# An encoder block on one core: the levels 0 to 5 of a gated recurrence multiplied and taken in pairs, in every second slot

### What is the reference?

```python
proj = h @ w_in
y_hg  = _hgrn2_branch(q, i, f_fw, f_bw, g, ...)   # 8 heads of 128 channels
y_mla = _mla_branch(...)                          # softmax(q k^T) v, 8 heads
y_mem = _memory_branch(...)                       # 4 heads
merged = sum of sigmoid(gate_b) * (y_b @ w_branch[b])
h = LN(ALPHA * h + merged @ w_o)
h = LN(ALPHA * h + (silu(h @ w_gate) * (h @ w_up)) @ w_down)

# the recurrence, for each head and each direction:
#   S_t = diag(f_t) S_{t-1} + k_t v_t^T ;   o_t = S_t^T q_t ;   k = 1 - f
```

### Which lines change?

Levels 0 and 1, 2 and 3, 4 and 5 are each multiplied in one go, in the slot in which the odd one of them was multiplied before; the even one is thus multiplied one slot later. VectorE takes both in the slot in which it took the odd one. `hg_make` and the packing stand where they stood, and no wait is added or removed in the code. Levels from 6 on (`s > HG_TILED`, which is 5) and steps 9 and 11 are unchanged.

```diff
@@ VectorE, slot(n) @@
                 now = hg_at(n, 2)
                 if now:
-                    hg_take(*now)
+                    p, s = now
+                    if s > HG_TILED:
+                        hg_take(p, s)
+                    elif s % 2:
+                        hg_take(p, s - 1)
+                        hg_take(p, s)
                 attention(n)
@@ TensorE, after(n) @@
                 now = hg_at(n, 1)
                 if now:
-                    hg_multiply(*now)
+                    p, s = now
+                    if s > HG_TILED:
+                        hg_multiply(p, s)
+                    elif s % 2:
+                        hg_multiply(p, s - 1)
+                        hg_multiply(p, s)
                 attention(n)
```

### What did one profiled run look like?

One profiled execution on the slowest core, in us unless ns is written; L12 is line 12 of the kernel. 1 busy time (PEld: TensorE's weight loads), 2 busy tenths in 40 slices (PEclk: granted clock), 3 DMA queues, 4 the chain that ended last, 5 costly groups with the idle time before them and its releaser, 6 DMA issues.

```text
span 1722.7 us, 20696 instructions
## 1 busy us (share of the span) xinstructions
PE 1711.1 (99%) x8868; PEld 1430.3 (83%) x8868; DVE 1186.9 (69%) x998; ACT 830.7 (48%) x680; POOL 93.2 (5%) x87
## 2 busy tenths in 40 slices
PE   9999999999999999999999999999999999999999
PEld 8888888888888888888888887888888888888886
DVE  5765655678675846444666778888889898865445
ACT  5455544454544445444444626455545545554332
POOL 0000002212131300000000000000000000000000
PEclk9999999999999999999999999999999999999999
DMA  9666655545444556756787939787878876978553
GB/s 345 246 250 209 211 194 196 171 164 189 166 160 172 186 193 225 266 180 228 256 270 232 407 122 308 226 254 217 276 234 256 245 251 161 269 244 305 195 194 124
DMA packets 121334, 387.44 MB, mean 225 GB/s; under 512 B 8608, under 2 KB 43808, under 8 KB 102688
## 3 DMA queue, kind: packets, MB, share of 16 engines
q1 hardware_dynamic: 112384, 364.56, 62.2%
q0 software_dynamic: 2720, 10.49, 3.3%
q10 hardware_dynamic: 6144, 11.14, 1.7%
HBM read 359.82 MB, written 25.69 MB: 224 GB/s over the span
## 4 chain that ended last, share of the span: by engine, by line
PE 94%; DMA 3%; DVE 2%; ACT 1%; issue 1%; SPq 0%; ACTq 0%
PE pair L1981 16%; PE pair L1983 16%; PE pair L1982 16%; PE pair L1955 8%; PE pair L1953 5%; PE pair L2260 4%; PE pair L2261 4%; PE pair L2262 4%; DMA raw<-in_stream 3%; PE side L2241 3%; PE side L2240 3%; PE side L2242 3%; PE pair L2240 1%; PE pair L2241 1%; PE pair L2242 1%; DVE weight_lo L1266 1%
## 5 line engine op out<-in xcount | busy, mean ns | idle before, releaser
L1266 DVE TENSOR_TENSOR weight_lo<-raw,weight_hi 128x2048 fp32r<-128x2048 f32 x213 | 490.5, 2304 | 365.0 <-ACT weight_hi L882 363.6
L882 ACT ACTIVATE weight_hi<-raw 128x2048 fp32r<-128x2048 f32 x213 | 408.2, 1916 | 534.3 <-DMA raw<-in_stream 534.1
L1981 PE MATMUL pair<-weight_hi,act_both 128*128 128x512 f32 x672 | 267.9, 399 | 2.0 <-DVE weight_lo L1266 2.0
L1983 PE MATMUL pair<-weight_hi,act_both 128*128 128x512 f32 x672 | 262.0, 390 | 0.0
L1982 PE MATMUL pair<-weight_lo,act_both 128*128 128x512 f32 x672 | 261.8, 390 | 0.0
L1955 PE MATMUL pair<-act_both,weight_hi 128*128 128x512 f32 x600 | 211.2, 394 | 0.0
L1166 ACT ACTIVATE part_hi<-part_raw 128x2048 fp32r<-128x2048 f32 x60 | 113.6, 1912 | 128.2 <-DVE part_raw L1735 53.3
L1953 PE MATMUL pair<-act_both,weight_lo 128*128 128x256 f32 x640 | 172.8, 280 | 0.0
L1715 DVE TENSOR_TENSOR part_lo<-part_raw,part_hi 128x2048 fp32r<-128x2048 f32 x60 | 136.6, 2284 | 40.7 <-ACT part_hi L1166 40.7
L1981 PEld LDWEIGHTS pair<-weight_hi,act_both 128*128 128x128 f32 x672 | 126.2, 188 | 29.2 <-issue 2.2
L1983 PEld LDWEIGHTS pair<-weight_hi,act_both 128*128 128x128 f32 x672 | 126.1, 188 | 26.7
(11 more groups left out here) (306 smaller groups left out, 2745.4 us busy)
## 6 DMA issues: line engine op xcount, KB each, us to landing
raw<-in_stream SPq DMA_DIRECT2D x259, 1024.0 KB, 5.3
part_raw<-in_stream SPq DMA_DIRECT2D x30, 1024.0 KB, 7.1
scratch<-spill ACTq DMA_DIRECT2D x40, 256.0 KB, 3.7
part_raw<-in_stream POOLq DMA_DIRECT2D x10, 1024.0 KB, 11.2
ln_rows<-in_ln_rows SPq DMA_DIRECT2D x6, 1024.0 KB, 9.4
gate<-scratch SPq DMA_DIRECT2D x12, 512.0 KB, 6.7
ff_scratch<-ff_blocks SPq DMA_DIRECT2D x11, 512.0 KB, 4.3
ff_land<-ff_scratch SPq DMA_DIRECT2D x44, 128.0 KB, 5.5
```

The lines of the kernel that those rows point to most:

```text
L882: act.activation(hi_of(n), raw_of(n), ACT.Copy).then_inc(extra_h if extra(n) else h_ready, 1)
L1266: dve.tensor_tensor(lo_of(n), raw_of(n), hi_of(n).bitcast(F32), ALU.subtract)\
L1981: pe.matmul(out, hi[:, k0 + k, tok], w_hi[:, k, :], start=first and k == 0, stop=False)
L1983: mm = pe.matmul(out, lo[:, k0 + k, tok], w_hi[:, k, :], start=False, stop=last and k == 3)
```

### How long did it take before?

| | |
|---|---|
| median of 3 runs | 1723.17 us (1722.96 to 1724.51) |
| the profiled execution: time, span | 1724.34 us, 1722.7 us |
| TensorE (PE) busy | 1711.1 us, 99% of the span |
| weight loads (PEld) busy | 1430.3 us, 83% |
| VectorE busy | 1186.9 us, 69% |
| ScalarE busy | 830.7 us, 48% |
| GpSimd busy | 93.2 us, 5% |
| chain that ended last, by engine | PE 94%, DMA 3%, DVE 2%, ACT 1%, issue 1% |
| granted TensorE clock | full in all 40 slices |

### What was expected?

TensorE's stream was taken to bound the kernel. Stalls of 9.0 us less a gain of 4.0 gave +5.0 on the median of 1723.17, forecast 1728.0 us, range 1724.0 to 1732.5.

### Faster or slower?

New time over old: 1.0038, so close to no change.

| | kernel before | changed kernel |
|---|---|---|
| median (range) | 1723.09 us (1722.54 to 1725.15, 6 runs) | 1729.76 us (1729.04 to 1732.78, 6 runs) |
| ratio, with its 95% interval | | 1.0038 [1.0028, 1.0048] |
| profiled execution: span | 1722.7 us | 1728.5 us |
| mean granted clock of TensorE in it | 1.000 | 0.999 |

The changed kernel is slower by 0.38%: 6.7 us in the medians, between 5 and 8 us by the interval. The time lies inside the forecast range (1724.0 to 1732.5) and 1.8 us above the forecast of 1728.0. The two traces tell how much of the working was right.

The account below looks back on a forecast made before the run.

Parts of the forecast that it names:

- gain, 12 merges: Second level in one go pays no way in and out of the small tiles: 0.33 us each, 4.0 in all.
- A: Pair 0, step 6 to 7: TensorE waits for ScalarE's late copy emptying v_hg's bank, stall 0.8 us.
- B: Pair 1, step 6 to 8: normalisation comes late for TensorE, stall 0.4 us, between 0 and 0.9.
- C: Pair 2, step 2 to 3: head 2's exponential queued behind the packing delays turning the probabilities, stall 4.8 us.
- D: Pair 2, step 4: copy prob_t queued behind the packing delays multiplying the values, stall 1.4 us.
- E: Pair 2, step 6 to 7: late takes and normalisation delay level 6 and turning the probabilities, stall 1.6 us.
- pair 3: Exponentials stand in steps 1 and 5, with no new wait before them: stall 0.
- rival 3: TensorE's clock falls in the stall at C: once gives 1729.8 us, twice 1731.6; chance 20%.
- Rivals 1, 2 and 4: 1: cover holds, only gain left, 1719.2, 8%; 2: A and B covered, 1726.3, 20%; 4: second level pays fully, 1732.2, 8%.

Follow-up runs that it names:

- level_twice: The kernel before, with each level 0 to 5 multiplied twice in a row into the same bank: 1731.15 us, ratio 1.0039 to the kernel before.
- not_pair_2: The changed kernel, but the levels of pair 2 multiplied and taken one at a time as before: 1723.31 us, ratio 0.9994 to the kernel before.
- before_three_buffers: The kernel before with a third q_hat/k_hat buffer, levels not merged: 1724.25 us, ratio 1.0002 to the kernel before.
- three_normalise_first: The changed kernel with a third q_hat/k_hat buffer and VectorE's normalisation ahead of the takes: 1720.92 us, ratio 0.9986 to the kernel before.
- filled_gap: The changed kernel with 20 extra TensorE matmuls ahead of the wait for head 2's normalisation: 1729.25 us, ratio 1.0030 to the kernel before.
- attention_first: The changed kernel with ScalarE's attention part ahead of the packing in steps 2, 4 and 6: 1724.57 us, ratio 1.0009 to the kernel before.
- three_buffers_again: Repeat of the changed kernel with a third q_hat/k_hat buffer, VectorE's order unchanged: 1721.42 us, ratio 0.9985 to the kernel before.

### Why was the prediction right, and where it wasn't?

The prediction's steps beside what the trace shows (times from the start of the merged level; us):

| step | predicted | measured |
|---|---|---|
| gain, 12 merges | 12 x 0.33 = 4.0 | 12 x 0.28 = 3.4 |
| A, v_hg's bank | 4.5 - 3.6 = 0.8 | 4.08 (326.25 to 330.33), 0.5 lost |
| B, pair 1 | 0.4 | 0.25 |
| C, the turning | 11.2 - 6.36 = 4.8 | 11.15, 4.8 lost |
| D, the values | 2.13 - 0.66 = 1.4 | 1.85 (492.50 to 494.35), 1.2 lost |
| E, up to the turning | 8.75 - 7.1 = 1.6 | 8.59 (508.07 to 516.66), 1.5 lost |
| pair 3 | 0 | 0 |
| clock behind C | not in the sum; rival 3 with 1.8 | 1.4 to 2.7 |
| sum | +5.0 | +6.1, with the clock 1.4 |

**Right**: that TensorE's stream is the time, so that a stop adds in full; nothing of the 6.1 was given back up to 640 us. Right was also to follow the wait on ScalarE's queue through what stands behind it: C is exact to 0.05 although it is a chain of ten terms over two engines. A part of that is luck: the added take was 0.79, not 0.65, and the low half 0.68, not 0.60, while the rounding was 1.81, not 1.91, and the last step to TensorE 0.05, not 0.2; this evens out. The runs with one part undone bear the cause out: without the buffer's wait A, B, D and E are gone and C is down to a wait of 0.3 to 0.6; with the attention ahead of that wait D is gone and C halved; and pair 2 alone holds the loss.

**Terms that were mis-sized**: the gain per merge, 0.33 where 0.28 came (level_twice: 0.31 for a second level, not 0.26 to 0.27), 0.6 in all. A, D and E are each some 0.1 to 0.3 too large, since consecutive instructions of ScalarE overlap by about 0.1: the second packing copy starts 0.32 behind a first of 0.42, and the rounding starts 1.22 behind the merged level at A (326.25 to 327.47), where 1.40 was used. The price of the clock was taken as 1.8 from the start of the span; it is 1.4 for a fall of 3.41 us and 2.7 for one of 6.83. B (0.25 against 0.4) and pair 3 (0) came near without a trace of their own; B was seen only as a shift between the two traces.

**The step that failed** is that the clock was kept out of the likeliest case. The sum without it, 1728.0, is 1.8 under the median of 1729.76, and rival 3's one fall, 1729.8, hit it. That it hit to 0.04 is luck: the stalls were taken 0.75 too large, the gain 0.6 too large and the price of the fall 0.4 too large, and by their mean clocks ten of the 16 executions lost more to the clock than one such fall. In every profiled execution that had the wait of 4.6 us, the clock fell. The prediction had a row that pointed the other way (2.2 us of waiting at full speed) and none for a gap of twice the length. With the measured terms and the clock at full, the loss would be 4.7, and with one fall 6.1, where the first comparison's medians are 6.7 apart. The rule of the Trainium skill, "TensorE: Matmul & The Clock Gate", part 1, that idling brings the clock to half, agrees with this trace (0.52 from 484.90 to 488.00), and should have had more than 20%. The same page's 62 ns for each matmul with hardware decode off ("Wait — 56ns, not 53.3ns?") would have made the second level 1.0 us by the prediction's estimate; it is 0.31 here for 16 matmuls, 19 ns each, so that this rate isn't what holds here.

**Rivals 1, 2 and 4** fell: the cover didn't hold at C (4.8 lost), A and B weren't hidden though smaller than worked out, and the second level costs half of the first.

### What carries over to other kernels?

Merging two pieces of work on the engine that bounds the kernel also delays the release of the first one's operands. Before merging, count the buffers: what was packed two ahead needs three buffers if every second product comes a slot later, or the packer's whole in-order queue stops behind a wait that the code doesn't show as new. A stall that is longer than any that the kernel had should be priced with the clock's fall behind it, about a third on top here.

### What the hardware did that was not expected

A fall of the clock costs about half of that part of it in which TensorE works. In the changed kernel it lasted 3.41 us, of which 0.49 lay in the wait; half of the remaining 2.92 is 1.46, and 1.40 were measured. In its second trace it lasted 6.83 us (484.53 to 491.35) with 0.97 in the wait; half of the remaining 5.86 is 2.93, and 2.70 were measured.

It did not take a long stop. In not_pair_2 a wait of 1.88 us for weight_lo was enough around 938 us (granted clock 0.59 from 938 to 942 us):

```profile
938.26 0.47 PE L1986 MATMUL pair<-weight_hi,act_both 128*128 128x512 f32 x1 [1.88 <-DVE weight_lo L1266]
938.57 0.47 PE L1987 MATMUL pair<-weight_lo,act_both 128*128 128x512 f32 x1
938.83 0.63 PE L1988 MATMUL pair<-weight_hi,act_both 128*128 128x512 f32 x1
```

The third matmul has 0.63 instead of 0.39; the record of the clock has the fall at 938.75, 0.49 us after TensorE had gone on. A fall of the same 3.41 us stands near the start, 1.4 us behind the end of the first wait of 2.3 to 2.5 us, in before_three_buffers, level_twice and three_normalise_first, but not in the kernel before, where that wait was 2.2, nor in filled_gap, where it was 2.2 too. The 2.3 us at C in attention_first (2.26) and 1.9 us near 68 us in three_buffers_again passed without a fall. So the clock fell behind waits of 1.88, 2.31, 2.41 and 2.51 us and not behind others of 1.87 to 2.26, and behind 4.6 us it fell each time (three of three). What decides about the short ones wasn't tried and stays open. At 1.4 us for a fall it may be a part of why the spans of single executions of one kernel differ by 1 to 3 us.
